# ScalarE table sets loaded by hand, and one small group of functions moved, in a hybrid recurrent block with routed experts

**Trace summary.** One profiled execution on the slowest core, in us unless ns is written; L12 is line 12 of the kernel. 1 busy time (PEld: TensorE's weight loads), 2 busy tenths in 40 slices (PEclk: granted clock), 3 DMA queues, 4 the chain that ended last, 5 costly groups with the idle time before them and its releaser, 6 DMA issues. The chain is left out here.

```text
span 3247.3 us, 43675 instructions
## 1 busy us (share of the span) xinstructions
PE 2910.0 (90%) x14132; PEld 2452.6 (76%) x14133; DVE 1736.2 (53%) x2168; ACT 1516.7 (47%) x1900; POOL 697.5 (21%) x587
## 2 busy tenths in 40 slices
PE   5979979799889899559999889999999899999995
PEld 5978869797778788338788778777878778788874
DVE  3253023551143521556765786768675786765674
ACT  3453123552134531135644675657554675644464
POOL 4431314414034221230210121102120121200010
PEclk9968989779989599669999999999999999999997
DMA  4311523203333033376855897869675897865584
GB/s 107 85 27 52 150 85 98 59 20 105 136 92 91 1 84 118 143 259 221 280 194 192 278 334 249 277 238 318 215 276 192 280 327 253 271 203 190 194 276 172
DMA packets 396396, 579.64 MB, mean 178 GB/s; under 512 B 29344, under 2 KB 177312, under 8 KB 396224
## 3 DMA queue, kind: packets, MB, share of 16 engines
q1 hardware_dynamic: 376800, 536.07, 49.7%
q0 software_dynamic: 19488, 42.14, 4.9%
HBM read 543.08 MB, written 52.87 MB: 184 GB/s over the span
## 5 line engine op out<-in xcount | busy, mean ns | idle before, releaser
L1694 DVE TENSOR_TENSOR wlo<-raw,whi 128x2048 fp32r<-128x2048 f32 x389 | 889.9, 2291 | 383.3 <-ACT whi L1634 383.0
L1634 ACT CAST whi<-raw 128x2048 fp32r<-128x2048 f32 x389 | 741.8, 1911 | 191.7 <-PE eps L1561 103.9
L406 POOL TENSOR_TENSOR ring_parts<-ring,ring_parts 128x1024 fp32r<-128x1024 f32 x120 | 287.0, 2397 | 719.0 <-ACTq L725 719.0
L927 PE MATMUL ps<-xrow_parts,ring_parts 128*128 128x384 f32 x1728 | 320.5, 338 | 0.0
L927 PEld LDWEIGHTS ps<-xrow_parts,ring_parts 128*128 128x128 f32 x1728 | 300.7, 188 | 3.2 <-issue 0.5
L1482 POOL DMA_INDIRECT sum_rows<-yA,toA x33 | 67.4, 2043 | 1094.8 <-ACT yB L1678 766.8
L1561 PE MATMUL eps<-whi,xhiA 128*128 128x512 f32 x1024 | 292.2, 408 | 7.0 <-issue 7.0
L1561 PE MATMUL eps<-wlo,xhiA 128*128 128x512 f32 x1024 | 280.6, 397 | 0.0
L1561 PE MATMUL eps<-whi,xloA 128*128 128x512 f32 x1024 | 277.9, 394 | 0.0
L750 ACT CAST ring_parts<-ring 128x1024 fp32r<-128x1024 f32 x120 | 125.7, 1048 | 316.5 <-DMA ring<-w_in 311.7
L1561 PEld LDWEIGHTS eps<-wlo,xhiA 128*128 128x128 f32 x1024 | 195.7, 191 | 44.1
(11 more groups left out here) (370 smaller groups left out, 4570.1 us busy)
## 6 DMA issues: line engine op xcount, KB each, us to landing
raw<-exp_w_gu SPq DMA_DIRECT2D x261, 1024.0 KB, 5.4
raw<-exp_w_down SPq DMA_DIRECT2D x128, 1024.0 KB, 5.5
ring<-w_in SPq DMA_DIRECT2D x120, 512.0 KB, 3.9
ring<-w_out SPq DMA_DIRECT2D x12, 1024.0 KB, 7.5
xrow<-rows SPq DMA_DIRECT2D x7, 1536.0 KB, 7.6
ring<-w_branch_hg SPq DMA_DIRECT2D x12, 512.0 KB, 3.4
ring<-w_branch_ml SPq DMA_DIRECT2D x12, 512.0 KB, 3.4
h_rows<-region SPq DMA_DIRECT2D x3, 1536.0 KB, 12.2
```

The lines of the kernel that those rows point to most:

```text
L406: g.tensor_tensor(lo_part(n), raw_part(n), hi_part(n).bitcast(F32), ALU.subtract)\
L927: last = t.matmul(o, left[a](k), right[b](k), start=a + b + k == 0, stop=b == 1 and k == KD - 1)
L1634: a.copy(whi[:, n % NHL], raw[:, n % NRAW]).then_inc(ev("hi_made"), 1)
L1694: v.tensor_tensor(wlo[:, n % NHL], raw[:, n % NRAW], whi[:, n % NHL].bitcast(F32), ALU.subtract)\
```

**Timings so far.**

- time, median of 3 runs: 3260.16 us (3251.42 to 3265.53)
- the profiled execution's own time: 3248.93 us
- its span: 3247.3 us
- mean granted TensorE clock: 0.924 of full speed
- PE busy: 2910.0 us (90%)
- DVE busy: 1736.2 us (53%)
- ACT busy: 1516.7 us (47%)
- POOL busy: 697.5 us (21%)
- DMA moved: 579.64 MB, mean 178 GB/s

**Reference program.**

```python
xn = rmsnorm(h, norm_mix[l])
proj = xn @ w_in[l]
...
f = lb + (1.0 - lb) * jax.nn.sigmoid(hf)
q_h = jax.nn.silu(hq)
logf_h = jnp.log(f)
o_h = hgrn2_chunkwise(q_h, k_h, v_h, logf_h)        # many exponentials
y_hg = head_rmsnorm(o_h, hg_norm[l]) * jax.nn.silu(hg)
...
c = jax.nn.silu(causal_depthwise_conv(mm, ...))
log_fm = jax.nn.log_sigmoid(gf)
o_m = mlstm_chunkwise(q_m, k_m, v_m, log_i, log_fm)
y_ml = (head_rmsnorm(o_m, ml_norm[l]) + ml_skip[l] * c) * jax.nn.sigmoid(mo)
g = jax.nn.sigmoid(gates)
merged = g[0] * (y_hg @ w_branch_hg[l]) + g[1] * (y_ml @ w_branch_ml[l])
h = h + merged @ w_out[l]
...
# each expert, over its rows
gu = xblk @ w_gu[e] + b_gu[e]
act = (up + 1.0) * gate * jax.nn.sigmoid(SWIGLU_ALPHA * gate)
y = act @ w_dn[e] + b_dn[e]
...
return rmsnorm(h, norm_final)
```

**Patch.** In the mixer the three functions on `rb` (Abs, Exp, Ln, 4x384 elements) move from behind the copies of `qm` and `km` to a place ahead of and around the logarithm of f. A span has eight loads, the expert stage one ahead of its loop.

```diff
--- before.py
+++ after.py
@@ -63,6 +63,14 @@
 
 C_HQ, C_HF, C_HI, C_HG, C_MM, C_MO, C_IF, C_G0 = 0, 512, 1024, 1536, 2048, 2560, 3072, 3080
 C_G1 = C_G0 + D
+
+
+SIGMOID, SQRT, LN, LN_EXP = 2, 3, 5, 6
+
+
+def functions(nc, act_set):
+
+    nc.scalar.add_instruction(mybir.InstLoadActFuncSet(name=nc.get_next_instruction_name(), act_func_set_id=act_set))
 
 
 class Events:
@@ -731,6 +739,7 @@
             def ready(name):
                 act.wait_ge(ev("ps_ready"), J.ready(name))
 
+            functions(nc, SIGMOID)
             act.wait_ge(ev("lbd"), 1)
 
             a.activation(lb[:], lb[:], ACT.Sigmoid, scale=-1.0).then_inc(ev("lbs"), 1)
@@ -738,6 +747,7 @@
             act.wait_ge(ev("x_loaded"), 16)
             for i in range(NCH):
                 a.activation(xs[i], xrow[:, i], ACT.Square, accum_out=ss[:, i, 0:1]).then_inc(ev("sq0"), 1)
+            functions(nc, SQRT)
             act.wait_ge(ev("sq0"), NCH)
             for i in range(NCH):
                 a.activation(ss[:, i, 0:1], ss[:, i, 0:1], ACT.Sqrt, scale=1.0 / D, bias=epsc[:, 0:1])\
@@ -780,8 +791,15 @@
                     ready(("hg", j))
                     link(a.activation(sgh[:, j], bank(("hg", j), P, SPAN), ACT.Sigmoid), "hg_sig")
                 hi(at["mo", 3])
+                functions(nc, LN_EXP)
+                act.wait_ge(ev("gf_sum"), 1)
+                link(a.activation(rb[:], ra[:], ACT.Abs))
+                link(a.activation(rb[:], rb[:], ACT.Exp, scale=-1.0))
+                functions(nc, LN)
                 act.wait_ge(ev("f_ready"), 1)
                 link(a.activation(kout, tmp1, ACT.Ln), "logf")
+                link(a.activation(rb[:], rb[:], ACT.Ln, bias=1.0), "lf_log")
+                functions(nc, LN_EXP)
                 for j in range(H):
                     ready(("qm", j))
                     link(a.mul(qm[:, j], bank(("qm", j), QK, SPAN), QK ** -0.5))
@@ -790,10 +808,6 @@
                     link(a.copy(km[:, j], bank(("km", j), QK, SPAN)), "qkm")
                     freed(("km", j))
 
-                act.wait_ge(ev("gf_sum"), 1)
-                link(a.activation(rb[:], ra[:], ACT.Abs))
-                link(a.activation(rb[:], rb[:], ACT.Exp, scale=-1.0))
-                link(a.activation(rb[:], rb[:], ACT.Ln, bias=1.0), "lf_log")
                 act.wait_ge(ev("qexp_arg"), 1)
                 link(a.activation(tmp1, tmp1, ACT.Exp), "qexp")
                 act.wait_ge(ev("kout_arg"), 1)
```

**Estimate beforehand.** TensorE, busy 2910 of 3247.3 us, was taken to bound the kernel. The terms 22 + 7.7 + 3.8 + 3.6 + 3.9 = 41 us, taken as 38, gave 3222 us, 8 times in 10 between 3204 and 3242.

**After the run.** New time over old: 0.9829, so faster.

| | before | after |
|---|---|---|
| time, median | 3262.43 us (3251.42 to 3265.53, 4 runs) | 3201.70 us (3199.90 to 3206.80, 4 runs) |
| ratio, 95% interval | | 0.9829 (0.9809 to 0.9849) |
| the profiled execution's own time | 3248.93 us | 3201.79 us |
| its span | 3247.3 us | 3200.2 us |
| mean granted TensorE clock | 0.924 | 0.928 |

The kernel is 1.5% to 1.9% faster. (The ratio of the two medians is 0.9814, inside the same interval.) The medians are 60.7 us apart, the two traces only 47.1 us: the profiled execution of before was faster than all four timed ones. TensorE was granted a mean clock of 0.924 in it, where later executions of the same kernel of 3262 to 3264 us were granted 0.918. The traces therefore show where the time went, but some 14 us too little of it.

What follows compares the result with a forecast made beforehand.

Steps and rivals of the forecast that it cites:

- Experts: Expert passes with one block: without the load at the start, TensorE's wait chain is 1.28 us shorter; 22 us over 17 passes.
- the second load of a pass: Expert passes: the load ahead of the sigmoid ends while VectorE still works on `wlo`; removing it is worth nothing more.
- Head norms: Mixer: two loads per norm, hidden under TensorE's scores except behind the last chunk; 2.57 us a span, 7.7 us in all.
- The wait for `dwp`: Mixer: with the moved functions the exponentials start some 1.2 us earlier and shorten this wait of TensorE; 3.6 us.
- Square-root load at a span's end: Mixer, end of each span: the load moves into a wait, saving 1.28 us three times; 3.8 us.
- Start, routing and final norm: Outside the mixer spans and expert passes: 1.3 us saved at each of the three places; 3.9 us.

**Why the prediction was right in direction and some 20 us short in size.**

The forecast was 3222 us, from 3204 to 3242; measured were 3201.7 us, 2 us below the range. By the ratio of 0.9829 and the 3260.2 us of before that the forecast started from, it would be 3204.4 us, at the very end of it. The direction held. With all loads put back by hand the kernel took 3255.4 us, so the change is worth 54 us by that comparison and 61 us by the one with the kernel before. The forecast was 38 us, from a sum of 41: 16 to 23 us too little.

**The main cause.** Loads of ScalarE's function tables that stood in front of work that TensorE, or VectorE for TensorE, was about to need are gone or stand elsewhere. Put back together, they lengthen the mixer by 30.3 us and the experts by 23.9 us. Of these 54 us, 33 us are idle time of TensorE (16.8 us in the mixer, 16.6 us in the experts). The rest goes with its clock: the lower of its two levels was granted for 47.7 us more in the mixer and 16.8 us more in the experts. Two parts carry most of what single reversals show: the load at the start of an expert pass (alone put back: 3230.5 us, +28.8 us) and the two loads in each head norm (alone put back: 3216.1 us, +14.4 us). A third is no load taken out but one moved: placed behind ScalarE's first weight split for the gates (the cast to "hi") instead of ahead of it, it costs 11.0 us (3212.7 us).

**Experts, 22 us for 17 one-block passes, from the load at the start of a pass: right in size, in part by luck.** The traces gained 21.4 us there. TensorE's wait for the first products of a one-block pass fell from 3.45 to 2.10 us, as forecast. TensorE's idle time in the stage fell by 22.5 us (79.0 to 56.5 us). But the 17 windows that hold such a pass give only some 17 us, as the lower clock level was granted for 39.7 us of the stage instead of 29.7; the 15 with a two-block pass alone, which were to give nothing, give 4.2 us, 68.9 to 68.7 us or 71.9 to 71.4 us each, for a reason that is not shown. A loss and a gain that the forecast did not have made up for each other. The statement that the second load of a pass, ahead of the sigmoid, is worth nothing was right: put back alone it made 3203.4 us, +1.7 us, within the scatter. What the step left out is the clock. With only the load at the start of a pass put back, the pass waits added 13.3 us, but the stage 29.9 us, with the lower clock level granted for 80.4 us of the stage instead of 39.7.

**Head norms, two loads each, nothing in the chunk loops and 7.7 us behind the last chunk: wrong in both halves.** The forecast took the 7.7 us from TensorE's wait before the branch projections, which stayed at 12.0 us for the three spans. That wait was never ScalarE's: in the changed kernel the last `om` is normalised at 277 us, TensorE comes to its transpose at 287.5 us, behind the first gate projections, and then waits 4.01 us for VectorE's branch products. I read a wait on VectorE as the tail of the norm without looking at what TensorE still had in front of the transpose. In the chunk loops, which I had called covered, the loads put back delayed ScalarE's release of PSUM banks and TensorE stood up to 0.91 us a chunk in front of its scores; the three loops were 12.9 us longer with them, of which 4.6 us are idle time and the rest goes with 16 us more at the lower clock level.

The changed kernel behind its last chunk, from the norm to the wait that did not move (timeline):

```profile
276.46 0.69 DVE L600 TENSOR_TENSOR om<-om,hs 128x512 f32<-128x512 f32 x1 [1.27 <-ACTq L733]
...
287.50 0.60 PE L1047 MATMUL ps<-ident,om 128*128 128x128 f32 x4
...
289.35 1.51 DVE L613 SCALAR_TENSOR_TENSOR conv<-ps,mln,conv 128x128 f32<-128x128 f32 x4
...
292.10 7.12 PE L981 MATMUL ps<-sgh,ring 128*128 128x384 f32 x16 [4.01 <-DVEq L459]
```

**The wait for `dwp` (three small products of VectorE), 3.6 us from an earlier exponential through the moved functions on `rb`: right wait, wrong cause, size under a third of what it gave.** It shrank by 12.7 us over three spans (31.1 to 18.4 us). With these three functions put back at their old place the kernel took 3199.6 us and the wait stayed at 18.3 us, so the regrouping brought nothing. With one load put behind the weight split, its place in the kernel before, the wait was 31.3 us again (3212.7 us). ScalarE's split releases GpSimd's subtractions, and while one of those runs VectorE's products stand still: three 4x4 products took 6.97 us, as long as the three subtractions beside them (6.94 us). In the changed kernel the first product, which starts 0.2 us ahead of GpSimd, took 0.22 us, the other two 2.32 and 2.27 us, and the three 4.88 us. The kernel before had the long form (timeline of before):

```profile
190.21 6.97 DVE L574 TENSOR_SCALAR dwp<-ident,ra 4x4 f32<-4x4 f32 x3
```

The load ahead of the split keeps GpSimd back by 1.3 us, until the keys are done. The Trainium skill, "SBUF — State Buffer", section "Who interferes with whom", says that VectorE and GpSimd share a port pair as an exclusive lock, and that the order of issue decides who blocks; these traces agree, with 0.22 us for a 4x4 product issued ahead of GpSimd and 2.37 us for the same product beside it.

**Square-root load at a span's end, 3.8 us: zero.** ScalarE reached it at 433.49 us with no wait behind it; the load only changed places with the squares, and the gain stood at 9.2 us before and 9.3 us after the span's end. The wait of ScalarE there, 9.7 us for TensorE, lies ahead of the four copies in front of the load; a load placed ahead of them was not tried.

**Start, routing and final norm, 3.9 us: zero.** The first matmul came 0.1 us earlier, the routing gained 0.2 us, and 47.6 us gained at the last matmul became 47.1 us at the end.

So two forecast terms that stood for 11.6 us (7.7 and 3.9) and one of 3.8 us came to nothing, and the mixer gave its 26 us in the traces by ways that the sum didn't hold. The chance of 0.85 for faster was well placed; the range, 2 us too high at its lower end, was drawn around a sum with no term for the clock.

**What a load costs.** Every load took 1283 ns. The Trainium skill, "ScalarE: Activation LUTs", section "What ACT_TABLE_LOAD costs", puts a switch at 1.28 us and a drain of 1.38 us, 2.66 us in all. The rows agree on the first and not on the second: in the head norm the logarithm started 1.29 us later with the load in front of it (246.97 to 248.26 us) and at once without. The measurement decides: 1.3 us.

**What stays open.** 11 of the mixer's 30.3 us show only when all loads are back. With all loads back, both of each expert pass among them, the expert stage took 1789.8 us; with the one at the start of a pass alone it took 1795.8 us, though it has fewer loads, because the lower clock was granted for 80.4 us instead of 56.5. What decides how often the clock falls isn't settled. It also moves between executions of the same instructions: the expert stage, with not a line of it changed, was 4.9 us longer in the trace with the head-norm loads back than in the changed kernel's, with 49.4 us at the lower level instead of 39.7. Differences of 5 us between stages of two traces are therefore not to be put down to an edit alone.

**What to carry to other kernels.**

An engine that is idle half of the time can still have its small costs in front of what the busiest engine needs next; ask for each such cost what is released behind it (a PSUM bank, a cast, another engine's subtraction), not only what consumes its own result. Where two engines share a port, the order of two instructions on a third engine can decide which gets it first: here one load ahead of or behind a cast was worth 11 us with nothing taken out. Read a saved wait with its clock: 13 us of waits put back were 29 us of time, with 41 us more at the lower level, and a wait laid at the door of one engine should first be checked against what the waiting engine still had to do before it.

**What the hardware showed unexpectedly.**

Three consecutive one-block passes ran at a mean clock of 1.00 with all loads back, in 41 us each; the same three took 43.0, 41.7 and 41.6 us with only the load at the start of a pass put back, where the mean was 0.92 to 0.96:

```profile
1842.00:1883.00 41.00, 36.89 (x168) 29.31 (x167) 34.83 (x32) 29.70 (x26) 8.63 (x8) 1.00 0.95 330
1883.00:1924.00 41.00, 36.88 (x169) 29.31 (x167) 34.85 (x32) 29.70 (x26) 8.59 (x8) 1.00 0.98 334
1924.00:1965.00 41.00, 36.80 (x168) 29.29 (x167) 33.43 (x31) 29.30 (x26) 10.86 (x9) 1.00 0.97 333
```

The number of loads does not decide this. Later in the same execution with all loads back, passes of the same form took 42.8 and 43.0 us, with 6.8 us at the lower level in each. TensorE idled about 4.1 us in its passes at full clock and 3.8 us in those in which the clock fell, so the shorter idle time goes with the fall inside one kernel as well. In the changed kernel such a pass took 39.7 us where the clock stayed up and 40.7 us where it fell once. What decides between 41 and 43 us for nearly the same pass is not shown by any run here.
